# Wider loads for the narrow rounds of a mixture of experts, one more split down-projection, and norms whose scale and shift are applied as columns

**Trace summary.** One profiled execution on the slowest core, in us unless ns is written; L12 is line 12 of the kernel. 1 busy time (PEld: TensorE's weight loads), 2 busy tenths in 40 slices (PEclk: granted clock), 3 DMA queues, 4 the chain that ended last, 5 costly groups with the idle time before them and its releaser, 6 DMA issues.

```text
span 2746.4 us, 40367 instructions
## 1 busy us (share of the span) xinstructions
PE 2488.6 (91%) x16619; PEld 1712.7 (62%) x16619; DVE 1216.5 (44%) x1851; ACT 791.8 (29%) x1135; POOL 205.1 (7%) x247
## 2 busy tenths in 40 slices
PE   7998999998887877879998999989989998898998
PEld 2854679853443433436776767758845984654996
DVE  3206555424100001005755756757433642894664
ACT  2101544410000000004544545543412520101552
POOL 0402100000000000000000000000000014362000
PEclk9999999998999999999999998999999999899999
DMA  8728175576999999998765756766556554433452
GB/s 297 163 76 264 33 264 178 190 311 236 363 393 394 395 396 392 395 394 305 258 213 207 255 184 237 257 204 206 186 197 227 193 178 155 184 123 126 158 178 84
DMA packets 287830, 648.72 MB, mean 236 GB/s; under 512 B 12623, under 2 KB 102896, under 8 KB 274296
## 3 DMA queue, kind: packets, MB, share of 16 engines
q10 hardware_dynamic: 151440, 358.68, 35.8%
q1 hardware_dynamic: 130648, 275.51, 28.7%
q0 software_dynamic: 5584, 12.28, 2.4%
HBM read 645.38 MB, written 1.05 MB: 235 GB/s over the span
## 4 chain that ended last, share of the span: by engine, by line
PE 74%; DMA 14%; DVE 5%; ACTq 3%; issue 2%; ACT 1%; POOL 1%; SPq 0%; DVEq 0%; POOLq 0%
DMA ring<-in_moe_w 13%; PE bank L1475 7%; PE bank L1417 6%; PE bank L641 5%; PE bank L1435 5%; PE bank L1436 5%; PE bank L1434 5%; PE bank L643 4%; PE bank L642 4%; PE bank L656 3%; ACTq L509 3%; PE bank L1442 3%; PE bank L1443 3%; PE bank L1441 2%; PE bank L1833 2%
## 5 line engine op out<-in xcount | busy, mean ns | idle before, releaser
L994 DVE TENSOR_TENSOR w_low<-ring,w_high 128x1024 fp32r<-128x1024 f32 x252 | 305.3, 1223 | 129.1 <-ACT w_high L799 126.9
L799 ACT ACTIVATE w_high<-ring 128x1024 fp32r<-128x1024 f32 x252 | 265.3, 1059 | 196.8 <-PE bank L643 195.2
L1434 PE MATMUL bank<-ht_low,up_high 128*128 128x256 f32 x960 | 272.9, 284 | 0.0
L2251 DVE TENSOR_TENSOR ring_low<-ring,up_high 128x1024 fp32r<-128x1024 f32 x164 | 190.5, 1220 | 84.1 <-ACT up_high L1928 83.5
L978 DVE TENSOR_TENSOR HT<-HT,bank 128x256 f32<-128x256 f32 x35 | 14.7, 421 | 443.0 <-PE bank L615 425.6
L1475 PE MATMUL bank<-ring,arena 128*128 128x512 f32 x432 | 189.5, 600 | 0.7 <-ACT arena L1153 0.7
L1435 PE MATMUL bank<-ht_high_cf_up,up_high 128*128 128x256 f32 x640 | 183.0, 286 | 0.0
L1434 PEld LDWEIGHTS bank<-ht_low,up_high 128*128 128x128 f32 x960 | 180.3, 188 | 1.6 <-DVE arena L2152 1.5
L1436 PE MATMUL bank<-ht_high_cf_up,ring_low 128*128 128x256 f32 x640 | 181.1, 283 | 0.0
L1928 ACT ACTIVATE up_high<-ring 128x1024 fp32r<-128x1024 f32 x164 | 161.4, 1046 | 57.2 <-PE bank L1443 43.7
L615 PE MATMUL bank<-ring,arena 128*64 128x256 f32 x1120 | 135.8, 385 | 44.0 <-DMA ring<-in_moe_w 43.9
(11 more groups left out here) (396 smaller groups left out, 4337.2 us busy)
## 6 DMA issues: line engine op xcount, KB each, us to landing
ring<-in_moe_w ACTq DMA_DIRECT2D x340, 1024.0 KB, 13.8
ring<-in_w_ada SPq DMA_DIRECT2D x48, 1024.0 KB, 6.8
ring<-in_ada_w SPq DMA_DIRECT2D x48, 1024.0 KB, 4.9
ring<-in_ffn_w_up SPq DMA_DIRECT2D x44, 1024.0 KB, 5.0
ring<-in_ffn_w SPq DMA_DIRECT2D x33, 1024.0 KB, 5.2
ring<-in_ret_w_in SPq DMA_DIRECT2D x24, 1024.0 KB, 5.2
ring<-in_ffn_w_down SPq DMA_DIRECT2D x22, 1024.0 KB, 4.9
ring<-in_w_in SPq DMA_DIRECT2D x12, 1024.0 KB, 10.9
```

What stands on the lines that cost most here:

```text
L799: act.activation(WH[half % SPLIT][:, :], slot(moe_first + i)[:, HALF * (half % 2):HALF * (half % 2) + HALF], ACT.Copy)\
L994: dve.tensor_tensor(out=WL[half % SPLIT][:, :], in0=slot(i)[:, HALF * (half % 2):HALF * (half % 2) + HALF], in1=WH[half % SPLIT][:, :], op ...
L1434: pe.matmul(o, high, HT_LOW[:, k, :], start=k == 0, stop=False)
```

**Old kernel.**

- median of 3 runs: 2745.29 us (2744.81 to 2746.19)
- profiled execution, its own time: 2748.24 us
- profiled span: 2746.4 us
- busy: PE / PE weight load / DVE / ACT / POOL: 2488.6 / 1712.7 / 1216.5 / 791.8 / 205.1 us
- HBM read: 645.38 MB, 235 GB/s over the span
- chain that ended last, by engine: PE 74%, DMA 14%, DVE 5%, ACT queue 3%, issue 2%
- its largest lines: expert tiles' DMA 13%, L1475 (plain down-projections) 7%, L1417 6%

**Reference program.**

```python
h = rms_norm(x) * (1.0 + sc1) + sh1          # first block: also times a learned gain row
y = retention_mixer(h, ...)  or  s5_mixer(h, ...)
x = x + g1 * y
h = rms_norm(x) * (1.0 + sc2) + sh2
val, gate = jnp.split(h @ w_up, 2, axis=-1)
gate = conv(gate, conv_w) + conv_b
x = x + g2 * ((silu(gate) * val) @ w_down)

# mixture of experts, for each token its two experts e:
y += gate_e * ((silu(h @ moe_w1[e]) * (h @ moe_w3[e])) @ moe_w2[e])   # 1024 -> 3584 -> 1024
```

**Patch.** Narrow rounds: the hidden width is taken as one block of one chunk and three blocks of two chunks. A tile of w1 or w3 in a two-chunk block is 256 rows by 1024 columns (rows of 4 KB) in place of 512 by 512 (rows of 2 KB); a tile of w2 gives each partition two neighbouring rows (8 KB) in place of two rows 128 apart (4 KB each). Bytes and tile count are the same. ScalarE and VectorE work on a block at a time.

Middle down-projection: `cf_down0` is done with the split halves as the other two are, with four high-part buffers in place of eight; the S5 angles, which VectorE computed during that down-projection, are cut into three steps that stand between its weight subtractions, and ScalarE's exponent and sines likewise.

Norms (six of them; the one ahead of the experts and the two final ones keep their form): rows of scale and shift are turned into columns by small transposes; VectorE multiplies by 1/rms only, and scale and shift are applied while the transposed tokens are evacuated, in eight instructions per token tile in place of two. The last tile of a down-projection finishes one 512-column bank after the other, X is added to by those halves, and the second token tile's squares are summed in two halves. The rows of the next conditioning matrix (`rows_behind`), formerly all ahead of the transposes, are spread around them.

```diff
+NARROW_BLOCKS = [(0, 1)] + [(c, 2) for c in range(1, MOE_CHUNKS, 2)]
+BLOCK_STEPS = len(NARROW_BLOCKS) + 2
+
+
+def block_tiles(s):
+
+    return 2 * NARROW_BLOCKS[s][1]
+
+
+def block_upto(s):
+
+    return sum(n for _, n in NARROW_BLOCKS[:s + 1])
+
+
+def block_order():
+
+    order = []
+    for s in range(BLOCK_STEPS):
+        for name, block in (("w1", s), ("w2", s - 2), ("w3", s)):
+            if 0 <= block < len(NARROW_BLOCKS):
+                order += [(name, block, h) for h in range(block_tiles(block))]
     return order
...
-            return ring_of[n % len(ring_of)][:, :]
+            return ring_of[n % 4 if part == "cf_up0" and n >= UP_HALVES else n % len(ring_of)][:, :]
...
+        def block_load(act, e, i):
+
+            kind, s, h = block_list[i]
+            c, n = NARROW_BLOCKS[s]
+            j = moe_first + i
+            if kind == "w2":
+                src = A["moe_w2"][0].rearrange("e r n -> (e r) n")[bass.ds(e * FFE + (BANK * c + 256 * h), 256), :]
+                ins = act.dma_start(cols_of(j, 2), src.rearrange("(p k) n -> p k n", k=2))
+            else:
+                rows = BANK // n
+                src = A["moe_" + kind][0].rearrange("e r n -> (e r) n")[bass.ds(e * D + rows * h, rows), BANK * c:BANK * (c + n)]
+                ins = act.dma_start(cols_of(j, rows // P), src.rearrange("(k p) n -> p k n", p=P))
+            ins.then_inc(sa.landed[j % RING], 16)
...
             def narrow(g):
+                def up(kind, s, b):
+
+                    chunks = NARROW_BLOCKS[s][1]
+                    ks, cols = 4 // chunks, SEQ * chunks
+                    for h in range(block_tiles(s)):
+                        i = block_at[kind, s, h]
+                        tile_landed(pe, g, i)
+                        w = cols_of(moe_first + i, ks)
+                        for k in range(ks):
+                            for n in range(2):
+                                mm = pe.matmul(PS[b][64 * n:64 * n + 64, 0:cols], XGF[:, ks * h + k, :], w[:, k, cols * n:cols * n + cols],
+                                               start=h + k == 0, stop=ks * h + k == KD - 1)
+                        mm.then_inc(sem("tile_used"), 1)
 
                 pe.wait_ge(sem("xg_low"), g + 1)
-                for c in range(MOE_STEPS):
-                    if c < MOE_CHUNKS:
-                        if c >= 2:
-                            pe.wait_ge(sem("moe_silu"), g * MOE_CHUNKS + (c - 1))
-                        for h in range(2):
-                            i = tile_at["w1", c, h]
-                            tile_landed(pe, g, i)
-                            w = cols_of(moe_first + i, 4)
-                            for k in range(4):
-                                for n in range(2):
-                                    mm = pe.matmul(PS[c % 2][64 * n:64 * n + 64, 0:SEQ], XGF[:, 4 * h + k, :], w[:, k, SEQ * n:SEQ * n + SEQ],
-                                                   start=h + k == 0, stop=h == 1 and k == 3)
-                            mm.then_inc(sem("tile_used"), 1)
-                    if c == MOE_CHUNKS:
+                for s in range(BLOCK_STEPS):
+                    if s < BLOCKS:
+                        if s >= 2:
+                            pe.wait_ge(sem("moe_silu"), g * MOE_CHUNKS + block_upto(s - 2))
+                        up("w1", s, s % 2)
+                    if s == BLOCKS:
                         pe.wait_ge(sem("moe_silu"), g * MOE_CHUNKS + MOE_CHUNKS)
                         pe.wait_ge(sem("pick_ready"), g + 2)
                         gather()
-                    if 1 <= c <= MOE_CHUNKS:
-                        if c == 1:
+                    if 1 <= s <= BLOCKS:
+                        if s == 1:
                             pe.wait_ge(sem("x_added"), g + 1)
                         else:
-                            pe.wait_ge(sem("hid_turned"), g * MOE_CHUNKS + (c - 1))
-                        pe.wait_ge(sem("moe_hid"), g * MOE_CHUNKS + c)
-                        for b in range(2):
-                            o = SEQ * ((c - 1) % 2) + P * b
-                            mm = pe.transpose(PS[7][:, o:o + P], MS[(c - 1) % 2][:, P * b:P * b + P], ident[:, :])
-                        mm.then_inc(sem("moe_turned"), 1)
-                    if c >= 2:
-                        pe.wait_ge(sem("hid_turned"), g * MOE_CHUNKS + (c - 1))
-                        for h in range(2):
-                            i = tile_at["w2", c - 2, h]
+                            pe.wait_ge(sem("hid_turned"), g * MOE_CHUNKS + block_upto(s - 2))
+                        pe.wait_ge(sem("moe_hid"), g * MOE_CHUNKS + block_upto(s - 1))
+                        chunks = NARROW_BLOCKS[s - 1][1]
+                        for b in range(2 * chunks):
+                            o = SEQ * (b // 2) + b % 2
+                            mm = pe.transpose(PS[7][:, P * b:P * b + P], MS[(s - 1) % 2][:, o:o + SEQ - 1:2], ident[:, :])
+                        mm.then_inc(sem("moe_turned"), chunks)
+                    if s >= 2:
+                        pe.wait_ge(sem("hid_turned"), g * MOE_CHUNKS + block_upto(s - 2))
+                        for h in range(block_tiles(s - 2)):
+                            i = block_at["w2", s - 2, h]
                             tile_landed(pe, g, i)
                             w = cols_of(moe_first + i, 2)
-                            for b in range(2):
+                            group, b = divmod(2 * h, 2 * NARROW_BLOCKS[s - 2][1])
+                            for k in range(2):
                                 for n in range(2):
-                                    mm = pe.matmul(PS[4][64 * n:64 * n + 64, :], MHTN[c % 2][:, b, 64 * h:64 * h + 64], w[:, b, BANK * n:BANK * n + BANK],
-                                                   start=c == 2 and h + b == 0, stop=c == MOE_STEPS - 1 and h + b == 2)
+                                    mm = pe.matmul(PS[4][64 * n:64 * n + 64, :], MHTN[s % 2][:, b + k, 64 * group:64 * group + 64],
+                                                   w[:, k, BANK * n:BANK * n + BANK],
+                                                   start=s == 2 and h + k == 0, stop=i == NT - 1 and k == 1)
                             mm.then_inc(sem("tile_used"), 1)
-                    if c == MOE_STEPS - 1:
+                    if s == BLOCK_STEPS - 1:
                         turn_gates()
-                    if c < MOE_CHUNKS:
-                        if c == 1:
+                    if s < BLOCKS:
+                        if s == 1:
                             pe.wait_ge(sem("pgt_ready"), g + 1)
-                        for h in range(2):
-                            i = tile_at["w3", c, h]
-                            tile_landed(pe, g, i)
-                            w = cols_of(moe_first + i, 4)
-                            for k in range(4):
-                                for n in range(2):
-                                    mm = pe.matmul(PS[2 + c % 2][64 * n:64 * n + 64, 0:SEQ], XGF[:, 4 * h + k, :], w[:, k, SEQ * n:SEQ * n + SEQ],
-                                                   start=h + k == 0, stop=h == 1 and k == 3)
-                            mm.then_inc(sem("tile_used"), 1)
+                        up("w3", s, 2 + s % 2)
...
+                def block_ahead(i):
+
+                    tile_wait(act, g, i + AHEAD - RING)
+                    block_load(act, now if i + AHEAD < NT else after, (i + AHEAD) % NT)
...
+            def turn_columns(o, scale, shift, given=None):
+
+                rows = [scale, shift] + ([given] if given is not None else [])
+                for r, row in enumerate(rows):
+                    for k in range(KD):
+                        mm = pe.transpose(o[:, KD * r + k:KD * r + k + 1], row[0:1, P * k:P * k + P], ident[0:1, 0:1])
+                mm.then_inc(sem("cols_turned"), 1)
+
+            def turn(name, b=0, ahead=None):
 
                 i = TURN[name]
                 for t in range(TT):
+                    if ahead:
+                        ahead(t)
...
+            ROWS_ORDER = [(k, n) for k in range(2) for n in range(2)]
+            ROWS_FINAL = [(k, n) for n in range(2) for k in range(2)]
...
+                    final = j == FF // 256 - 1
                     for t in range(TT):
                         tok = slice(P * t, P * t + P)
-                        for k in range(2):
-                            for n in range(2):
-                                c = slice(BANK * n, BANK * n + BANK)
-                                mm = three_products(bank(4 + 2 * t + n), HID_HIGH[:, 2 * j + k, tok], hid_low(2 * j + k)[:, tok],
-                                                    high_of(part, UP_HALVES + 2 * j + k)[:, c], low_of(base + j, k)[:, c],
-                                                    j + k == 0, j == FF // 256 - 1 and k == 1)
-                        if j == FF // 256 - 1 and t == 0:
-                            mm.then_inc(sem("rows_first"), 1)
```

(207 more changed lines are left out.)

116 lines of the change are left out of this document (63 added, 53 removed).

**Outcome.** The edit saved 1.6% of the run time.

The changed kernel takes 2703.21 us (median, 2699.28 to 2704.54) against 2745.74 us for the kernel before: ratio 0.9843, 95% interval 0.9826 to 0.9860, so 42.5 us less. The profiled execution of the changed kernel took 2699.28 us with a span of 2697.3 us, the lowest of its runs, so its trace shows 49 us of difference and not 42.5.

What follows compares the result with a forecast made beforehand. Loads were taken to bound the narrow rounds, PE the middle down-projection, and a DVE, ACT and PE chain the norms. Savings of 22 + 12 + 19 = 53 us gave 2692 us, range 2670 to 2713.

Steps and rivals of the forecast that it cites:

- the prediction's strongest rival: Narrow rounds: loads already at the engines' ceiling whatever the row, loads pause, split down-projection starves; 2765 us; slower given 0.04.
- The same rival's pauses of the loads at each round's end: Narrow rounds: two-chunk blocks leave the ring full at each round's end, so loads pause for 10 us a round.
- 12 net: Middle down-projection, bound by PE: 75.6 us in plain fp32, 61.2 split, 14.4 less, minus some 2 us of stall.
- some 2 us are lost beside the S5 angles: Middle down-projection: angles standing between the weight subtractions may stall PE for some 2 us.
- Six norms win 3 us each and the final one 1.5: 19 us: Norms, PE waiting: shift additions go (1.24 us, twice), X additions and squares partly move ahead, finer evacuations give 0.5 each.
- this limit: Norms: where the conditioning rows' loads or the Fourier tables end the wait, less is won; no size given.
- The sum, 53 us and 2692: Whole kernel: 22 from narrow rounds, 12 from the middle down-projection, 19 from norms; range 2670 to 2713 us.

**Why the prediction was right, and which of its terms was not.**

The main cause of the 42.5 us (2745.74 to 2703.21) is the length of the rows that the narrow rounds of the experts load: 23.5 us by the two traces. With the changed kernel's blocks but the row lengths of before (2 and 4 KB in place of mostly 4 and 8), a round took 111.74 us again, as in the kernel before, in place of 107.07, and the kernel 2729.07 us, ratio 0.9927 in place of 0.9843.

- *The narrow rounds are bound by loads, and rows twice as long win 22 us by a cost per packet of 9 ns on each of 16 engines.* Right: 23.5 us. The rate went from 394 to 411 GB/s, so the loads had not been at a ceiling, as the prediction's strongest rival had it; 7,936 packets fewer in a round and 4.68 us less make 9.4 ns a packet on each engine (4.68 x 16 / 7,936). The forecast could be made ahead because the trace before held a second row length: 1 KB rows at 350 GB/s. The cost per packet is a fit; what the traces show is the rate at three mean row lengths, and the fit to two of them met the third. The Trainium skill, "DMA: Bandwidth & Descriptors", section "Why small descriptors are slow (HBM only)", tells of about 3 cycles of overhead per packet beside 32 bytes a cycle; an estimate from that alone is 1.7% for these rows, and the measured 4.2% is more than twice that. The measurement decides.
- *TensorE has slack there, so larger blocks neither help nor hurt.* Right: blocks with the old rows ran at the old pace, 111.74 us a round against 111.75. The same rival's pauses of the loads at each round's end did not show; the rate's lowest full slice in the narrow rounds is 390 GB/s. Nor did the split down-projection starve on its four buffers (61.4 us with them, in the next point).
- *The middle down-projection falls from 75.6 us by 12 net, as a split one of the same shape needs 61.2, and some 2 us are lost beside the S5 angles.* The size was right, 12.3 us (75.7 to 63.4), and so was the 2.0 us of stall, but not its cause, so that this part of the number was luck. With GpSimd's tables nearly left out and the angles and the four buffers in place, the stall went (61.4 us): the angles now come later, the tables that GpSimd makes of them run beside the weight subtractions, and these take 1.82 us on average in place of 1.24.
- *Six norms win 3 us each and the final one 1.5: 19 us.* This is the term that was mis-sized: with the norms of before put back and all else kept the kernel took 2713.17 us, ratio 0.9870, so all seven are worth about 7 us (by interval 0 to some 15). The norm's own chain did get shorter; a 1/rms product takes 0.75 us where two row operations took 1.30 and 1.24. The final norm won 1.4 us, from TensorE's last product to the end 10.5 us before and 9.1 after. But the six gaps together are only 3.4 us shorter. Two end with a load: ahead of the first feed-forward the gap went from 11.45 to 12.23 us, and ahead of the Fourier mixer nothing changed. Ahead of the middle feed-forward it went from 11.4 to 11.1, and the first weight tile landed 0.2 us before its end. With TensorE's conditioning rows there cut to almost nothing the gaps ahead of these two feed-forwards stayed at 12.6 and 11.4 us and ended with the first weight tile's load; with the conditioning loads in front of that tile cut to a quarter as well, they fell to 9.0 and 8.3. The prediction named this limit and then counted 3 us for every norm all the same. Ahead of S5, 0.6 us were won: the 1/rms products stand beside two GpSimd fills there and take 1.85 and 2.06 us, where the old row operations beside the same fills kept their 1.30 and 1.24. Ahead of retention 1.3 us were won in the gap and 2.1 in the products behind it, at a granted clock of 1.00 in place of 0.87, which no term of the sum held.
- *The sum, 53 us and 2692.* It came out 42.5, inside the range of 2670 to 2713. The rows put back gave 23 us and the norms put back 7, which leaves 12 for the down-projection and all else, with several us of uncertainty; the traces show 12.3 for it. The plain down-projection was not put back alone.

The two traces differ by 49 us and not by 42.5. In them the wide rounds, which the change leaves alone, took 2.8 us less after than before (581.98 and 579.20 from the first product of the first to the scatter of the last), and S5's input projection 2.9 us less (30.76 and 27.88). Over the traces of all kernels here these wide rounds took 578.9 to 583.7 us, and with the new norms S5's projection took 27.88 to 30.24, so the first difference lies inside what executions differ by, and the second is not much larger than that.

**What to carry to other kernels.**

Where a stretch is bound by loads, look for two stretches of the trace with different row lengths, fit a cost per packet and a cost per byte, and price longer rows with it; here a tile of the same bytes in fewer, longer rows cost nothing else. Before counting a shorter chain as won, ask for each place where it stands what else lands at the same moment: here the next weights landed 11 to 12 us after the end of the work ahead of two norms, and no shorter norm could beat them. And when work is moved off one engine's path, look at which engines it now runs beside, and in which form: the shorter norm instruction was the one that a GpSimd fill slowed.

**What the runs showed of the hardware.**

- VectorE and GpSimd slow each other, by kind of operand. Beside GpSimd's products, VectorE's subtraction of two SBUF operands took 1.82 us on average (at most 2.96) in place of 1.24, and one addition to X 2.54 in place of 0.69, while products that read a PSUM bank kept 0.69. Beside a fill, which only writes, the 1/rms product took 1.85 and 2.06 us in place of 0.75, while operations with two SBUF operands kept their 1.30 and 1.24. GpSimd's products of 1024 columns took about 2.9 us in place of 1.91. The Trainium skill, "SBUF — State Buffer", section "Who interferes with whom", says that the two share one port pair as an exclusive lock, taken by VectorE's faster modes and by its operations with two SBUF inputs when GpSimd reads SBUF. By that rule these are the pairs that collide, and the trace agrees.
- Four matmuls with 32 columns of weights on four column strips take no longer than one: three conditioning tiles took 2.78 us with all strips and 2.76 with one.
- What a shorter wait wins or loses behind it goes by the granted clock too. Retention's first 64 products took 14.05 us in all six traces with the new norms ahead of them (granted clock 1.00 in the changed kernel), and 16.16 and 15.52 (0.87 and 0.90) in the two with the norms of before; in the gap ahead TensorE had worked 6.7 of 16.1 us in the changed kernel and 6.0 of 17.4 in the kernel before. S5's input projection took anything from 27.88 us (1.00 in its first 8 us) to 30.24 (0.70, with GpSimd quiet) with the new norms, although TensorE had worked 4.7 us in the gap ahead of either, of 11.6 and of 10.1; one trace is not enough to price it. 1.00 is 2.4 GHz; the lower level, 1.2 GHz, reads 0.50.
